# A gated unit's u half, made in rows instead of columns

## The diff under test

u is made in rows: 128 tokens are held, 512 channels of weight are streamed, for each of three token tiles. The mix holds the turned spatial weights and streams up to 512 channels of v. VectorE adds u's bias, ScalarE takes the gelu, VectorE adds the mix's bias and multiplies in one instruction and transposes blocks of 32x32; 16 DMAs put the blocks into place (all on SyncE's queue in the four middle pieces, half of them on ScalarE's in the first and the last); then come rounding and the low part, now on VectorE. The six pieces of 512 channels share one buffer of rows. The first 512 channels of v are normalised wholly on VectorE. In the first feed-forward block the silu of tile 1 comes before the rounding of the block's first h, and the sum for tile 0 before a chunk's split.

```diff
 # TensorE
-                    for i in range(UB):
-                        for j in range(2):
...
-                            cols_tile(n0 + u_chunk(i), j, banks[6 + j][:, 0:TOK]).then_inc(ut_mm, 1)
-                        if i > 0:
-                            mix(i - 1)
...
-                            down(n0 + out_chunk(i - 2), u_tiles(i - 2), i == 2)
+                    def u_rows(c, t):
+                        bank = (6, 7, 6 if c > 1 else 4 * c)[t]
...
+                        if c > 1:
+                            pe.wait_ge(*((u_add, NT * c + 1) if t == 2 else (u_prod, NT * (c - 1) + 2 + t)))
+                        rows_group(b, n0 + u_chunk(c), t, banks[bank][:, :]).then_inc(ur_mm, 1)
+
+                    def mix(c, t):
+                        pe.wait_ge(*((ln_done, 2 * c) if c > 0 else (ln_first, 2)))
+                        if c == 0:
+                            pe.wait_ge(v_add, NT * VB)
+                        elif t < 2:
+                            pe.wait_ge(u_add, NT * c + (2, 3)[t])
+                        else:
+                            pe.wait_ge(u_prod, NT * c + 1)
+                        for g, at, end in mix_parts(c):
+                            mm = pe.matmul(banks[mix_bank(c, t)][:, at:end], w_turned[:, t // NP, g, :],
+                                           v[:, t, c * BANK + at:c * BANK + end], start=True, stop=True)
+                        mm.then_inc(mix_mm, 1)
...
+                    for c in range(1, UC):
+                        for t in range(NT):
+                            u_rows(c, t)
+                        mix(c, 0)
+                        mix(c, 1)
+                        pe.wait_ge(u_lo, NT * c)
+                        down(n0 + out_chunk(2 * c - 2), u_tiles(2 * c - 2), c == 1)
+                        mix(c, 2)
+                        if c < UC - 1:
+                            down(n0 + out_chunk(2 * c - 1), u_tiles(2 * c - 1), False)
 # VectorE
+                    def add_u_bias(c, t):
...
+                        dve.wait_ge(ur_mm, NT * c + t + 1)
+                        if c > 0:
+                            dve.wait_ge(u_lo, NT * (c - 1) + t + 1)
...
+                        dve.tensor_tensor(rows_u[:, t, :], banks[bank][:, :], bias_u[:, c % 2, :], ALU.add).then_inc(u_add, 1)
...
+                    for c in range(UC):
+                        if c > 0:
+                            for t in range(NT):
+                                add_u_bias(c, t)
+                        u_product(c, 0)
+                        if 0 < c < UC - 1:
+                            for h in range(2):
+                                split_chunk(n0 + u_chunk(c + 1) + h)
+                        u_product(c, 1)
+                        if c == 0:
+                            u_product(c, 2)
+                        if c < UC - 1:
+                            split_chunk(n0 + out_chunk(2 * c))
+                            if c > 0:
+                                u_product(c, 2)
+                            if 0 < c < UC - 1:
+                                normalise(2 * c + 2)
+                                normalise(2 * c + 3)
+                            split_chunk(n0 + out_chunk(2 * c + 1))
+                            lo_u(c)
...
 # SyncE
+                    def move_u(c, first, last, signal, quarters=range(4)):
+                        sp.wait_ge(u_turned, NT * c + last)
+                        for q in quarters:
+                            for r in range(4):
+                                sp.dma_start(rows_u[32 * q:32 * q + 32, first:last, r * P:(r + 1) * P],
+                                             turned_u[32 * r:32 * r + 32, first:last, q * P:(q + 1) * P]).then_inc(signal, 16)
 # ScalarE
+                    def hi_u(c, first=0, last=NT):
...
+                            act.wait_ge(u_moved, 256 * (c + 1))
 # ScalarE, first feed-forward block
                             silu(c, 2, X2, banks[0])
+                            if b == 0:
+                                silu(c, 1, P4, banks[6])
                             act.wait_ge(f_lo, FORMS * (f + 1))
                             hi_h(0)
```

More of the change, by code:

```diff
@@ L297, in build_trunk @@
         v_stored = sem("v_stored")
-        ut_mm = sem("ut_mm")
+        ur_mm = sem("ur_mm")
+        ln_first = sem("ln_first")
+        bias_u_in = [sem(f"bias_u_in{i}") for i in range(2)]
+        u_add = sem("u_add")
         u_gelu = sem("u_gelu")
         mix_mm = sem("mix_mm")
-        mix_out = sem("mix_out")
         u_prod = sem("u_prod")
+        u_turned = sem("u_turned")
+        u_moved = sem("u_moved")
+        u_last = sem("u_last")
         u_hi = sem("u_hi")
         u_lo = sem("u_lo")
-        u_lo_last = sem("u_lo_last")
         stored = sem("stored")
@@ L338, in split_done, with mix_parts, mix_bank @@
             return w_lo, n - 1
+        def mix_parts(c):
+            group = HALF // SPATIAL
+            ends = sorted({c * BANK, (c + 1) * BANK} | {g * group for g in range(SPATIAL) if c * BANK < g * group < (c + 1) * BANK})
+            return [(at // group, at - c * BANK, end - c * BANK) for at, end in zip(ends, ends[1:])]
+        def mix_bank(c, t):
+            return (1, 2, 3)[t] if c == 0 else (7, 6, 7)[t]
         R0Z = DV + RANK
@@ L599, in _, with load_out @@
                         load_wide(n0 + 2 * i, w_in, HALF + i * BANK, head_parts(b) if i == 0 else range(2))
[L600 to L606, removed]
-                        load(n0 + out_chunk(i), w_out[:, 2 * i:2 * i + 2, :])
+                    def load_out(i):
+                        load(n0 + out_chunk(i), w_out[:, 2 * i:2 * i + 2, :])
+                    def move_u(c, first, last, signal, quarters=range(4)):
[4 more added lines that the diff above has]
+                                             turned_u[32 * r:32 * r + 32, first:last, q * P:(q + 1) * P]).then_inc(signal, 16)
+                    load_wide(n0 + u_chunk(0), w_in, 0)
+                    load_wide(n0 + u_chunk(1), w_in, BANK)
+                    load_out(0)
+                    load_out(1)
+                    move_u(0, 0, NT, u_moved, range(2))
+                    for c in range(1, UC):
+                        if c + 1 < UC:
+                            load_wide(n0 + u_chunk(c + 1), w_in, (c + 1) * BANK)
+                        load_out(2 * c)
+                        load_out(2 * c + 1)
+                        if c + 1 < UC:
+                            move_u(c, 0, NT, u_moved)
+                    move_u(UC - 1, 0, 1, u_moved, range(2))
+                    move_u(UC - 1, 1, NT, u_last, range(2))
+                    load_gains(b)
             for t in range(NT):
@@ L830, in _ @@
                         round_chunk(at + DOWN)
-                        silu(c, 1, P4, banks[6])
+                        if (b, c) != (0, 1):
+                            silu(c, 1, P4, banks[6])
                         round_chunk(at + DOWN + 1)
@@ L971, in _ @@
                             gelu_v(blk, t)
-                    def gelu_u(i):
-                        for j in range(2):
[L975 to L995, removed]
-                        if i > 0:
[L997 to L1000, removed]
+                    def gelu_u(c, t):
+                        act.wait_ge(u_add, NT * c + t + 1)
+                        act.activation(rows_u[:, t, :], rows_u[:, t, :], ACT.Gelu).then_inc(u_gelu, 1)
@@ new lines, in move_u @@
+                    def move_u(c, first, last, signal):
+                        act.wait_ge(u_turned, NT * c + last)
+                        for q in range(2, 4):
+                            for r in range(4):
+                                act.dma_start(rows_u[32 * q:32 * q + 32, first:last, r * P:(r + 1) * P],
+                                              turned_u[32 * r:32 * r + 32, first:last, q * P:(q + 1) * P]).then_inc(signal, 16)
+                    def hi_u(c, first=0, last=NT):
+                        if (c, last) == (UC - 1, NT):
+                            act.wait_ge(u_last, 256)
+                        else:
+                            act.wait_ge(u_moved, 256 * (c + 1))
+                        if c >= 2:
+                            act.wait_ge(down_mm, down0[b] + 2 * c - 2)
+                        for t in range(first, last):
+                            act.activation(uhi[:, c % 2 * 4:c % 2 * 4 + 4, tokens(t)].rearrange("p k (r i) -> p k r i", i=32),
+                                           rows_u[:, t, :].rearrange("p (r k i) -> p k r i", r=4, k=4), ACT.Copy).then_inc(u_hi, 1)
@@ new lines, in _ @@
+                    for h in range(2):
+                        round_chunk(n0 + u_chunk(1) + h)
+                    for c in range(UC):
+                        for t in range(2 if c == UC - 1 else NT):
+                            gelu_u(c, t)
+                        if 0 < c < UC - 1:
+                            for h in range(2):
+                                round_chunk(n0 + u_chunk(c + 1) + h)
```

(137 more changed lines are left out.)

102 lines of the change are left out of this document (29 added, 73 removed).

## The program it belongs to

```python
def sgu_mixer(x, w_in, b_in, ln_g, ln_b, w_s, b_s, w_out):
    z = jax.nn.gelu(x @ w_in + b_in, approximate=False)     # (384, 6144)
    u, v = jnp.split(z, 2, axis=-1)                         # 3072 each
    v = layer_norm(v, ln_g, ln_b)
    w = jnp.tril(w_s[:, :L, :L])                            # 4 groups of 768 channels, L = 128
    mixed = jnp.einsum('gts,bnsgc->bntgc', w, vg) + b_s[:, :L].T[:, :, None]
    y = (u * mixed.reshape(B, T, SGU_HALF)) @ w_out
    return y, v
```

## Where the time went without the edit

| what | value |
| --- | --- |
| median of three runs | 2019.21 us |
| the profiled execution | 2017.75 us, span 2015.9 us, granted clock 0.999 |
| TensorE busy | 2004.4 us (99%) |
| VectorE, ScalarE, GpSimd busy | 73%, 47%, 9% |
| chain that ended last | TensorE 96%, VectorE 2%, issue 1%, ScalarE 1% |
| rounding a whole chunk on ScalarE, making its low part on VectorE | 1.91 us, 2.29 us |
| a product, a 32x32-block transpose, a low part of 128x512 in a feed-forward block, on VectorE | 0.67, 0.71, 0.69 us |
| rounding 128x512 of a moved tile on ScalarE | 0.62 us |
| from issue to landing of a 1 MB load of an SGU weight chunk | 4.8 to 5.1 us |

### Profiler output for the unedited kernel

How to read it: one execution, slowest core, us unless ns; L and a number is a source line. 1 busy time by engine, 2 the same in 40 slices (tenths; PEclk the granted TensorE clock), 3 DMA queues, 4 the chain that set the end, 5 groups by cost and what they waited for, 6 DMA issues and landing times.

```text
span 2015.9 us, 23852 instructions
## 1 busy us (share of the span) xinstructions
PE 2004.4 (99%) x9352; PEld 1672.5 (83%) x9352; DVE 1478.9 (73%) x1284; ACT 939.0 (47%) x996; POOL 188.5 (9%) x179
## 2 busy tenths in 40 slices
PE   9999999999999999999999999999999999999998
PEld 7788888898788888888888888888999988888887
DVE  7887888737588888876987878665643479878785
ACT  6444544454355544445544444453333264544452
POOL 2000000002210000001000000010545420000000
PEclk9999999999999999999999999999999999999999
DMA  6544454463435455444444444454434434444442
GB/s 208 179 161 141 154 170 136 137 201 141 163 112 191 147 170 171 160 145 158 143 148 148 162 141 162 152 178 148 151 121 141 141 126 157 161 142 161 141 141 100
DMA packets 188614, 307.93 MB, mean 153 GB/s; under 512 B 16419, under 2 KB 88355, under 8 KB 188374
## 3 DMA queue, kind: packets, MB, share of 16 engines
q1 hardware_dynamic: 180390, 291.15, 43.3%
q0 software_dynamic: 4016, 13.67, 2.1%
q10 hardware_dynamic: 4096, 1.58, 0.3%
HBM read 273.31 MB, written 7.86 MB: 139 GB/s over the span
## 4 chain that ended last, share of the span: by engine, by line
PE 96%; DVE 2%; issue 1%; ACT 1%; DMA 0%; POOL 0%; SPq 0%; DVEq 0%; POOLq 0%; ACTq 0%
PE bank L1803 14%; PE bank L1805 13%; PE bank L1804 13%; PE bank L1747 11%; PE bank L1749 11%; PE bank L1748 11%; PE bank L1688 4%; PE bank L1687 4%; PE bank L1686 4%; PE bank L1737 2%; PE bank L1739 2%; PE bank L1738 2%; PE bank L2031 1%; DVE wlo_sb L1007 1%; PE bank L1673 1%
## 5 line engine op out<-in xcount | busy, mean ns | idle before, releaser
L1007 DVE TENSOR_TENSOR wlo_sb<-raw_sb,whi_sb 128x2048 fp32r<-128x2048 f32 (+1 forms) x327 | 743.9, 2284 | 327.3 <-ACT whi_sb L624 327.2
L624 ACT ACTIVATE whi_sb<-raw_sb 128x2048 fp32r<-128x2048 f32 (+1 forms) x327 | 620.8, 1910 | 595.0 <-PE bank L1805 205.7
L1803 PE MATMUL bank<-whi_sb,xhi_sb 128*128 128x512 f32 x784 | 305.1, 389 | 2.2 <-ACT rows_g_sb L786 2.2
L1804 PE MATMUL bank<-wlo_sb,xhi_sb 128*128 128x512 f32 x784 | 305.0, 389 | 0.0
L1805 PE MATMUL bank<-whi_sb,xlo_sb 128*128 128x512 f32 x784 | 305.0, 389 | 0.0
L1747 PE MATMUL bank<-whi_sb,hhi_sb 128*128 128x512 f32 x768 | 299.0, 389 | 0.0
L1749 PE MATMUL bank<-whi_sb,hlo_sb 128*128 128x512 f32 x768 | 298.8, 389 | 0.0
L1748 PE MATMUL bank<-wlo_sb,hhi_sb 128*128 128x512 f32 x768 | 298.8, 389 | 0.0
L1803 PE MATMUL bank<-whi_sb,fhi_sb 128*128 128x512 f32 x448 | 177.8, 397 | 0.1
L1803 PEld LDWEIGHTS bank<-whi_sb,xhi_sb 128*128 128x128 f32 x784 | 147.2, 188 | 33.0 <-ACT rows_g_sb L786 2.6
L1804 PE MATMUL bank<-wlo_sb,fhi_sb 128*128 128x512 f32 x448 | 174.6, 390 | 0.0
(11 more groups left out here) (217 smaller groups left out, 2729.3 us busy)
## 6 DMA issues: line engine op xcount, KB each, us to landing
raw_sb<-ffn_w_up SPq DMA_DIRECT2D x64, 1024.0 KB, 6.7
raw_sb<-ffn_w_down SPq DMA_DIRECT2D x64, 1024.0 KB, 5.0
raw_sb<-ffn_w_gate SPq DMA_DIRECT2D x62, 1024.0 KB, 5.2
raw_sb<-sgu_w_in SPq DMA_DIRECT2D x24, 1024.0 KB, 5.1
moved_sb<-turned_sb SPq DMA_DIRECT2D x448, 48.0 KB, 1.9
raw_sb<-sgu_w_out SPq DMA_DIRECT2D x12, 1024.0 KB, 4.8
raw_sb<-gla_w_in SPq DMA_DIRECT2D x11, 1024.0 KB, 5.3
raw_sb<-gla_w_out SPq DMA_DIRECT2D x4, 1024.0 KB, 4.8
```

Of the source, the lines that this page charges most:

```text
L624: act.activation(whi[:, slot_of[n], filled(n)], raws[raw_of[n]][:, filled(n)], ACT.Copy).then_inc(w_hi, 1)
L1007: dve.tensor_tensor(wlo[:, slot_of[n], filled(n)], raws[raw_of[n]][:, filled(n)], whi[:, slot_of[n], filled(n)].bitcast(F32), ALU.subtract ...
L1803: pe.matmul(out, high, w_hi_part, start=first and k == 0, stop=False, skip_group_check=True)
L1804: pe.matmul(out, high, w_lo_part, start=False, stop=False, skip_group_check=True)
```

## Measured

Change in run time: +0.8%.

The kernel after the change took 2034.9 us (median of four runs, 2032.72 to 2037.14) against 2018.27 us before: slower by 0.8%, ratio 1.008 with a 95% interval of [1.0068, 1.0091]. The profiled execution after took 2032.72 us, its span is 2030.9 us at a mean granted clock of 0.996; the span before was 2015.9 us at 0.999. The difference to explain in the two traces is therefore 15.0 us.

What follows compares the result with a forecast made beforehand. TensorE, busy 99% of the span, was taken to bound the kernel where the change acts. The sum was 2019.2 - 5.4 saved + 10 of added waits, about 2024 us, range 2014 to 2031.

Steps and rivals of the forecast that it cites:

- What it saves: On TensorE: u in rows 1.9 us, the mix about 1.3 us, the silu wait of 2.15 us, together about 5.4 us.
- wait on a silu: TensorE's 2.15 us wait should go, because the silu now comes before the rounding of h.
- steps of rounded products: Matmuls of 384 tokens at 0.173 us and 512 columns at 0.227 us imply about 0.013 us fixed cost per matmul.
- The wait in the four middle pieces: TensorE waits 1 to 3.5 us in each, about 9 us together, for a chain of 21 to 23.5 us.
- the move: In the middle pieces' chain: 13.7 us from first issue to first rounding, of which 16 issues alone are 10.2.
- The time that TensorE has before it needs the result: Until the next piece's third row group: mix 0.9, down projection 8.2, two row groups 10.9, about 20 us.
- 1 to 2 us more around the first and last pieces: TensorE waits 1 to 2 us more there, beside about 9 us in the four middle pieces.
- The strongest way to the other side: Weights land early, moves take 10.2 us plus a short landing, chain just fits: about 2014 us; faster by over 0.2%: 0.22.

## Looking back

### Why the prediction was right in direction and wrong in size

The forecast was 2024 us, between 2014 and 2031; the kernel took 2034.9. The main cause, half of the 16.6 us that it lost, is order on a queue that is worked off in order. The last piece's rows of u were moved by DMAs on SyncE's queue, and the gains and the first weights of the next block stood behind them: issued at 1624.0 us where the kernel before had issued them at 1592.9. Their rounding held up the squares and the scaling that lead to the next block's input, and TensorE stood idle for 6.6 us and then ran at 1.2 GHz for a while, which cost another 1.5 to 1.8 us. With only those loads put between the two moves of the last piece the kernel took 2026.7 us, 8.2 less than the 2034.9 of the change. With the first piece's products earlier on VectorE and the middle moves on two queues as well it took 2022.8, and with the weights held back until each move had landed 2019.4, no different from the kernel before (2019.1 at the same time).

What it saves, forecast at 5.4 us (1.9 for u, 1.3 for the mix, 2.15 for the wait on a silu): right in sum. The trace after leaves about 5.5 us of saving once 16.5 us of waits and 4.0 us of lower clock are taken from the 15.0 us between the spans. The mix gave about 1.9 us where 1.3 was forecast: 0.020 us for each of 96 instructions less, where 0.013 had been worked out from steps of rounded products, and the mix is a plain float32 product. The silu's part, made alone, took the kernel to 2015.81 us, 3.3 less than before by the medians, about 2 by the spans (2014.1 against 2015.9).

The wait in the four middle pieces, forecast at 1 to 3.5 us each and 9 together: right in place and releaser, too large in size. It measured 1.57, 1.62, 0.78 and 1.27, together 5.2. The mis-sized term is the move, taken as 13.7 us from first issue to first rounding out of one case in a feed-forward block; in these pieces it took 12.4, 12.5, 11.6 and 11.9. The time that TensorE has before it needs the result, forecast at about 20 us, was 20.1 in the first of them. Issuing these moves on two queues helped only once the weights were kept out of their way: alone it left the kernel at 2033.3 us.

"1 to 2 us more around the first and last pieces": this is the step that failed. It measured 4.4 + 6.6 + 0.3 = 11.3 us of waits. For the first piece, the chain (a normalising pass of 5.1 us ahead of the last tile's product, then the move, and the low parts) was not laid out against TensorE's lead. With that pass put behind the products the wait fell from 4.4 to 2.2 us, but later waits grew and the kernel took 2034.3; what keeps the rest is not shown. For the last piece only TensorE's reads of u were followed; what else SyncE's queue had to issue behind the move, the next block's weights, was not looked for, although the diff put the gains behind the moves and the loads after them.

The lower clock had no term in the sum at all. It added about 4.0 us behind two waits, a quarter of the measured loss. The clock before was 0.999 for the whole execution, and stayed at 1.00 behind the 2.15 us wait for the silu, so nothing in that trace showed such a price; the gap between 2031, the upper end of the range, and 2034.9 is about as large as this term.

The strongest way to the other side, that the chain just fits and the time is 2014 us, would have needed all of those waits to vanish. With the loads between the moves, the earlier products, the two queues and the held-back weights together the waits still had about 5.5 us left (2.25 at the second piece's mix, 1.5 at row groups, 1.0 and 0.8 at the end), as much as the change saves, and the time was 2019.4. With u left in columns and only the silu moved it was 2015.8: as measured here, making u in rows did not pay, even with these repairs.

### What to carry to other kernels

When DMAs are added to a queue that also prefetches, write down what stands behind them in that queue and when it was issued before: the price is paid by whatever was prefetched, here the weights of the next block, behind the stage that the change touches. A chain that ends within a microsecond or two of the engine's lead should be counted as a wait, and a wait on TensorE of several us as more than its own length. Splitting small DMAs over two queues helped here only once the large loads behind them were kept from going out between.

### What the runs showed of the hardware

The price of a wait on TensorE was not steady. After 4.4 and 6.6 us of waiting the granted clock was 0.50 for the next 4 us or so. After shorter waits it went both ways, and the length did not decide it. With only the first piece's products put earlier it stayed at 1.00 behind a wait of 2.24 us and fell to 0.50 behind waits of 1.87 and 2.84 us. With the next block's loads between the moves, the products earlier and the moves on two queues it fell to 0.50 behind a wait of 2.27 us and stayed at 1.00 behind one of 3.05 us, as these two stretches around its end show:

```profile
1522.00:1524.00 2.00, 1.67 (x7) 1.41 (x8) 0.87 (x2) 1.23 (x2) 0.00 (x0) 1.00 0.89 347
1524.00:1526.00 2.00, 2.00 (x10) 1.63 (x10) 0.00 (x0) 0.00 (x0) 0.00 (x0) 1.00 0.02 9
```

Small DMAs were bound by their issue: 16 of 48 KB took 10.2 to 11.1 us on one queue, 0.64 to 0.69 each, while one landed some 2 us after its issue. Two queues halved the issue, to 5.1 us on SyncE's where nothing else went on, but with weights sent between, the rows were in use only 6.7 us after the last block's issue; with the weights held back, 3.0 us after it. The Trainium skill (DMA: Bandwidth & Descriptors, section "Issuing engines are not separate DMA queues") says that DMAs from different engines run on the same DMA engines and interleave, which these runs agree with, and that issuing from several engines only saves issue time, usually small beside the transfer; for these 48 KB moves it was the larger part.
